# At each seam of a two-block transformer kernel, TensorE does the third weight slot's first half ahead of the turn of the second token block

## The chip, the cores and the metric

The kernel runs on one core of one Trainium2 chip. The metric is the device time of one execution in microseconds. Before the change the median of three timed runs is 988.63 us (987.84 to 988.88).

## What is computed

A sequence of 256 tokens with a width of 1024 goes through two blocks, all in float32.

The first block adds two branches to its input `x`. The mixer takes `rms_norm(x)` through one wide projection into a gated recurrent branch, a gated linear attention and a block attention, joins them and multiplies by `w_out`; the result is normalised and added. Then comes a gated feed-forward, again normalised and added:

```python
h = rms_norm(x, pre_ffn_norm[l])
f = (jax.nn.silu(h @ w_ffn_gate[l]) * (h @ w_ffn_up[l])) @ w_ffn_down[l]
x = x + rms_norm(f, post_ffn_norm[l])
```

The second block has two layers. Each computes shifts, scales and gates from a condition vector `c`, modulates `x`, mixes it (a short convolution in the first layer, a forgetting attention in the second), and normalises `alpha * x + gate * y` with a layer norm; then it does the same with a gated feed-forward of width 2816:

```python
h = modulate(x, sh2, sc2)
y = swiglu(h, ffn_w_gate[l], ffn_w_up[l], ffn_w_down[l])
x = layer_norm(DEEPNORM_ALPHA * x + g2[:, None, :] * y, ln2_g[l], ln2_b[l])
```

## The kernel before, in words

**Precision.** Every float32 product is made of three products of a reduced type: each weight and each activation is split into a high part (a rounded copy, written by ScalarE, called ACT in the rows) and a low part (value minus high part, written by VectorE, DVE in the rows). TensorE multiplies high by high, low by high and high by low, and adds them in PSUM.

**Weight slots.** The weights come as 146 slots of 1 MB. SP loads slot after slot into four landing places (`load`, L333), each as soon as VectorE is done with the place's last slot. ACT's `high(n)` (L774, work at L779) and VectorE's `low(n)` (L1182, work at L1185) split a slot; TensorE waits for the semaphore `w_lo`, that is for the low part, before it uses a slot.

**Token blocks.** The 256 tokens are two blocks of 128. Between stages a block is normalised, turned by eight TensorE transposes (`turn`, L465, work at L470), and taken out of PSUM by ACT and VectorE together (`take`, L785 and L1191): both scale pairs of features (L797 or L795, L1202 or L1200), ACT writes the high parts (L801), VectorE the low parts (L1207). `take_lo` counts the four pairs of a block.

**Seams.** Where the last product of a stage ends and the next stage begins, `first_slots` (L499) does the first three slots of the new stage in halves by token block, so that the first token block can be worked on while the second is still being normalised. It is called at four seams: into FFN0 (L633), CONV (L644), FFN1 (L667) and FFN2 (L754). A half for the first block (`f_half` with `tb` 0, L388) is 16 matmuls of 256 columns (L399); a half for the second block has 32, since the low weights are multiplied there for both blocks (L401). The first slot's halves wait for the take pair by pair; each half waits for the low part of its slot.

**The order on the other engines.** Every engine runs its own list in the order written, and they meet by semaphores. At the seams into FFN0, FFN1 and FFN2, VectorE makes the low part of the third slot between the sum and the scaling of the second block (L1540 to L1542, L1589 to L1591, L1707 to L1709). At the seam into CONV the addition that releases the turn comes first and the low part of the third slot after it (L1551, L1552). The take of the second block stands behind both, and behind that take stand the splits of the slots that follow.

**Adaptive weights.** During FFN0, CONV, FFN1 and the attention, VectorE also multiplies the weights of the shifts and scales by the condition row (`ada_step`, L1231, work at L1239). POOL loads them (L1743) into two landing places of their own. Around the seam into FFN1 POOL first stores one gate as a row in memory (L1771) and loads it back on all partitions (L1748), and then issues these loads.

**PSUM.** The turn of the second token block writes banks 2 and 3; the third slot's product uses banks 0 and 1, which hold the turn of the first token block until its take is done.

Of the kernel before, what the change touches and what calls it, by code (L numbers as in the profile page):

```python
# [368 lines left out]
def tensor_program(c):  # L369
# [18 lines left out]
    def f_half(name, bank, xs, tb, blocks=2, stage=None):  # L388

        s = at[name]  # L390
        h, tok = s % NHL, slice(tb * P, tb * P + P)
        pe.wait_ge(sig("w_lo"), s + 1)
        for b in range(blocks):
            out = ps[:, bank + b, :].rearrange("p (a n) -> p a n", a=2)
            for k in range(KB):
                w = slice(k * COLS + b * P, k * COLS + b * P + P)
                if stage is not None and b == 0 and k % 2 == 0:
                    pe.wait_ge(sig("take_lo"), 4 * (2 * stage + tb) + k // 2 + 1)
                pe.matmul(out[:, :, tok], hi[:, h, w], xs[:, k, :, tok], start=(tb == 0 and k == 0), stop=False, skip_group_check=True)  # L399
                if tb == NT - 1:  # L400
                    last = pe.matmul(out[:, 0, :], lo[:, h, w], xs[:, k, 0, :], start=False, stop=(k == KB - 1), skip_group_check=True)  # L401
        if tb == NT - 1:
            last.then_inc(sig("w_used"), 1)
# [61 lines left out]
    def turn(stage, source, tb):  # L465
        for first in range(2):
            for p in (first, first + 2):
                for k in range(2):
                    feature = (2 * p + k) * P
                    tr = pe.transpose(c.turned_pair(stage, tb, p, k), source[:, feature:feature + P], c.ident[:, :])  # L470
            tr.then_inc(sig("turned"), 1)
# [27 lines left out]
    def first_slots(names, banks, xs, stage, ready, value, source):  # L499

        f_half(names[0], banks[0], xs, 0, 2, stage)
        f_half(names[1], banks[1], xs, 0)
        pe.wait_ge(sig(ready), value)
        turn(stage, source, 1)
        f_half(names[2], banks[2], xs, 0)
        f_half(names[0], banks[0], xs, 1, 2, stage)
        f_half(names[1], banks[1], xs, 1)
        f_half(names[2], banks[2], xs, 1)
# [122 lines left out]
    t_half("w_out768", 0, xs_b, 6, 1, False, True)  # L631

    first_slots(("gate0.0", "up0.0", "gate0.1"), (4, 6, 0), c.x_of[0], FFN0, "normed", 4, c.scr[1])  # L633
    feed_forward(0)
    down_half(0, TURNS - 3, 0)
# [6 lines left out]
    down_half(0, TURNS - 1, 1)  # L642

    first_slots(("c0", "v0", "b0"), (4, 6, 0), xs_a, CONV, "x_added", 4, c.x_res[:, 1, :])  # L644
    names = list(CONV_BANK)
    for n in range(3, 12):
# [18 lines left out]

    pe.wait_ge(sig("f_sum"), SUM["b3"])
    first_slots(("gate1.0", "up1.0", "gate1.1"), (4, 6, 0), c.x_of[1], FFN1, "normed", 6, c.scr[1])  # L667
    feed_forward(1)
    down_half(1, TURNS - 3, 0)
# [1263 lines left out]
```

## Time and profile before

| | us |
|---|---|
| median of three timed runs | 988.63 |
| the profiled execution's own time | 985.77 |
| its span, first to last instruction | 984.5 |
| TensorE (PE) busy | 911.0 |
| VectorE (DVE) busy | 738.2 |
| ScalarE (ACT) busy | 487.0 |
| mean granted TensorE clock | 0.975 |

The profile shows one execution. Busy time is the time in which an engine has an instruction at work; weight loads of TensorE (PEld) run beside its matmuls (PE). A granted clock of 1.00 is TensorE's full clock of 2.4 GHz, 0.50 its other level of 1.2 GHz; a value between the two is a mean over the stretch.

### The profile page before, as it was taken

Reading aid. Unit: us, or ns where it says so; the run is one execution under the profiler, and the core shown is the slowest. Engines: PE = TensorE matmul, PEld = TensorE weight load, DVE = VectorE, ACT = ScalarE, POOL = GpSimd, SP = SyncE. Lnnn points to the kernel's source line nnn. Section 1 sums busy time; section 2 is a strip of 40 time slices with the busy share of each in tenths; the row PEclk is TensorE's granted clock in tenths of the full one; section 3 lists DMA queues with packets and bytes.
Section 4 is the critical chain, followed back from the end, with each engine's and each line's share of the span. In section 5 each row is a group of like instructions: output and inputs, shape, how many; then the busy total and the mean of one; then the engine's idle time right before and its main releaser. Section 6 shows DMA issues by size and latency. Waiting matters only on the chain.

```text
span 984.5 us, 12841 instructions
## 1 busy us (share of the span) xinstructions
PE 911.0 (93%) x5152; PEld 781.8 (79%) x5152; DVE 738.2 (75%) x978; ACT 487.0 (49%) x641; POOL 67.9 (7%) x140
## 2 busy tenths in 40 slices
PE   3899988999999899998999999999999599999996
PEld 2799868888887788878788887777877488888885
DVE  4666566978887689976899887878785769665565
ACT  3687545545444545454444445465563445444451
POOL 4000001100000010001000000010000000000000
PEclk9999999999999999998999999999999789999999
DMA  5435547887888787545898877355646466747421
GB/s 205 186 130 174 207 157 276 308 335 301 338 300 177 273 293 263 214 171 205 346 328 313 333 298 291 129 153 195 229 157 240 160 251 183 271 171 256 171 86 43
DMA packets 33163, 224.43 MB, mean 228 GB/s; under 512 B 3840, under 2 KB 4368, under 8 KB 7120
## 3 DMA queue, kind: packets, MB, share of 16 engines
q1 hardware_dynamic: 22208, 155.33, 43.5%
q0 software_dynamic: 10576, 67.92, 19.3%
q8 instruction: 41, 0.67, 0.3%
q10 hardware_dynamic: 320, 0.37, 0.1%
q14 instruction: 18, 0.15, 0.1%
HBM read 222.54 MB, written 1.06 MB: 227 GB/s over the span
## 4 chain that ended last, share of the span: by engine, by line
PE 59%; DVE 18%; DMA 7%; ACT 7%; issue 6%; POOL 2%; SPq 0%; ACTq 0%; DVEq 0%; POOLq 0%
PE ps L383 19%; PE ps L413 17%; PE ps L382 8%; DVE lo L1185 5%; PE ps L435 4%; DMA landing<-in_ada 4%; DVE landing L1239 3%; ACT hi L779 3%; DMA landing<-in_weights 2%; PE ps L399 2%; PE ps L479 1%; PE ps L385 1%; DMA gate_rows<-ada_cols 1%; PE ps L470 1%; DVE work L1274 1%
## 5 line engine op out<-in xcount | busy, mean ns | idle before, releaser
L1185 DVE TENSOR_TENSOR lo<-landing,hi 128x2048 fp32r<-128x2048 f32 x146 | 331.7, 2288 | 61.3 <-ACT hi L779 61.1
L383 PE MATMUL ps<-xs_a,hi 128*128 128x512 f32 x816 | 283.2, 397 | 3.7 <-DVE lo L1185 3.7
L779 ACT ACTIVATE hi<-landing 128x2048 fp32r<-128x2048 f32 x146 | 275.7, 1906 | 11.0 <-DMA landing<-in_weights 9.3
L382 PE MATMUL ps<-xs_a,lo 128*128 128x256 f32 x714 | 199.1, 279 | 0.0
L383 PEld LDWEIGHTS ps<-xs_a,hi 128*128 128x128 f32 x816 | 147.7, 188 | 33.9 <-issue 5.7
L1239 DVE SCALAR_TENSOR_TENSOR landing<-landing,work 128x1024 f32<-128x1024 f32 x112 | 132.4, 1220 | 18.5 <-DMA landing<-in_ada 18.5
L413 PE MATMUL ps<-hi,xs_b 128*128 128x512 f32 x480 | 136.3, 395 | 6.9 <-DVE xs_b L1368 3.4
L382 PEld LDWEIGHTS ps<-xs_a,lo 128*128 128x128 f32 x714 | 134.6, 189 | 4.6
L383 PE MATMUL ps<-xs_b,hi 128*128 128x512 f32 x368 | 127.8, 397 | 1.4 <-DVE lo L1185 1.4
L413 PEld LDWEIGHTS ps<-hi,xs_b 128*128 128x128 f32 x480 | 90.1, 190 | 27.4 <-DVE xs_b L1368 4.3
L382 PE MATMUL ps<-xs_b,lo 128*128 128x256 f32 x322 | 89.8, 279 | 0.0
L413 PE MATMUL ps<-hi,xs_a 128*128 128x512 f32 x304 | 85.9, 397 | 1.9 <-DVE lo L1185 1.2
L889 ACT ACTIVATE half<-ps 128x512 f32<-128x512 f32 x33 | 19.7, 597 | 120.1 <-PE ps L383 112.2
L383 PEld LDWEIGHTS ps<-xs_b,hi 128*128 128x128 f32 x368 | 66.6, 188 | 15.1 <-issue 2.4
L413 PE MATMUL ps<-lo,xs_b 128*128 128x512 f32 x240 | 75.1, 395 | 0.0
L413 PEld LDWEIGHTS ps<-hi,xs_a 128*128 128x128 f32 x304 | 57.3, 191 | 15.2 <-issue 2.3
L399 PE MATMUL ps<-xs_a,hi 128*128 128x256 f32 x320 | 63.4, 302 | 4.9 <-DVE lo L1185 4.1
L1353 DVE TENSOR_TENSOR work<-ps,half 128x512 f32<-128x512 f32 x33 | 22.8, 690 | 54.5 <-ACT half L889 54.5
L382 PEld LDWEIGHTS ps<-xs_b,lo 128*128 128x128 f32 x322 | 60.7, 189 | 2.1
L399 PEld LDWEIGHTS ps<-xs_a,hi 128*128 128x128 f32 x320 | 54.3, 209 | 6.8 <-DVE lo L1185 4.8
L1743 POOL DMA_DIRECT2D landing<-in_ada x56 | 29.9, 534 | 428.8 <-DVE landing L1239 428.8
L413 PEld LDWEIGHTS ps<-lo,xs_b 128*128 128x128 f32 x240 | 45.9, 191 | 9.9
(259 smaller groups left out, 1164.0 us busy)
## 6 DMA issues: line engine op xcount, KB each, us to landing
landing<-in_weights SPq DMA_DIRECT2D x146, 1024.0 KB, 5.5
landing<-in_ada POOLq DMA_DIRECT2D x56, 1024.0 KB, 5.1
work<-gate_rows POOLq DMA_DIRECT2D x4, 512.0 KB, 8.3
work<-in_ln_g POOLq DMA_DIRECT2D x4, 512.0 KB, 5.5
work<-in_ln_b POOLq DMA_DIRECT2D x4, 512.0 KB, 8.4
x_res<-in_x SPq DMA_DIRECT2D x2, 512.0 KB, 4.8
work<-in_moba_bias POOLq DMA_DIRECT2D x1, 1024.0 KB, 5.1
out<-x_res SPq DMA_DIRECT2D x4, 256.0 KB, 2.1
```

Source lines behind the costliest of these rows:

```text
L382: pe.matmul(out[:, 0:S], lo[:, h, w], xs[:, k, 0, :], start=False, stop=False)
L383: last = pe.matmul(out, hi[:, h, w], xs[:, k, :, :].rearrange("p a n -> p (a n)"), start=(k == 0), stop=(k == KB - 1))
L385: pe.matmul(out[:, 0:S], lo[:, h, w], xs[:, k, 0, :], start=False, stop=False)
L399: pe.matmul(out[:, :, tok], hi[:, h, w], xs[:, k, :, tok], start=(tb == 0 and k == 0), stop=False, skip_group_check=True)
L413: last = pe.matmul(ps[:, base + 2 * tb + side, :], xs[:, k0 + k, xpart, tok], w, start=first and k == 0 and xpart == 0 and wpart is hi, st ...
L435: last = pe.matmul(out, weights, xs[:, k, xpart, :], start=(k == 0 and n == 0), stop=(k == KB - 1 and n == 2))
L779: act.activation(c.hi[:, n % NHL, :], c.raw[:, place, :], ACT.Copy).then_inc(sig("w_hi"), 1)
L889: act.activation(half[:, 0, :, :], ps[:, bank:bank + 2, S:2 * S], ACT.Copy).then_inc(sig("gate_low"), 1)
L1185: dve.tensor_tensor(c.lo[:, h, :], c.raw[:, place, :], c.hi[:, h, :].bitcast(F32), ALU.subtract).then_inc(sig("w_lo"), 1)
L1239: dve.scalar_tensor_tensor(w, w, 1.0, c.c_row, ALU.mult, ALU.mult, accum_out=total[:, 2 * part + b:2 * part + b + 1]).then_inc(sig("ada_mu ...
L1353: dve.tensor_tensor(c.gg[:, 0, :, :], ps[:, bank:bank + 2, 0:S], half[:, 0, :, :], ALU.add).then_inc(sig("gate_sum"), 1)
L1743: pool.dma_start(c.ada_raw[:, place, :].rearrange("p (k n) -> p k n", k=2), t["ada"][q].rearrange("p (k n) -> p k n", k=2)).then_inc(sig(f ...
```

## The change

In `first_slots` one line moves up by two: the half of the third slot for the first token block is now issued ahead of the wait for the second block's normalisation and ahead of the turn. All four seams call this function. Nothing changes on the other engines.

```diff
         f_half(names[0], banks[0], xs, 0, 2, stage)
         f_half(names[1], banks[1], xs, 0)
+        f_half(names[2], banks[2], xs, 0)
         pe.wait_ge(sig(ready), value)
         turn(stage, source, 1)
-        f_half(names[2], banks[2], xs, 0)
         f_half(names[0], banks[0], xs, 1, 2, stage)
         f_half(names[1], banks[1], xs, 1)
         f_half(names[2], banks[2], xs, 1)
```

## Rows read from the trace of the kernel before

**Rows 1.** The page: TensorE's busy time, and the chain that ended last, by engine

```profile
PE 911.0 (93%) x5152; PEld 781.8 (79%) x5152; DVE 738.2 (75%) x978; ACT 487.0 (49%) x641; POOL 67.9 (7%) x140
...
PE 59%; DVE 18%; DMA 7%; ACT 7%; issue 6%; POOL 2%; SPq 0%; ACTq 0%; DVEq 0%; POOLq 0%
```

**Rows 2.** Timeline, seam into FFN0: start, us, engine, line, operands, count [idle before <- releaser]

```profile
142.29 3.99 PE L399 MATMUL ps<-xs_a,hi 128*128 128x256 f32 x32
...
147.06 2.28 DVE L1185 TENSOR_TENSOR lo<-landing,hi 128x2048 fp32r<-128x2048 f32 x1
...
150.92 1.97 PE L470 MATMUL ps<-masks,work 128*128 128x128 f32 x8 [4.64 <-DVE work L1261]
...
152.99 0.63 ACT L795 ACTIVATE half<-ps,cols 128x128 f32<-128x128 f32 x2 [4.66 <-PE ps L470]
...
155.08 0.76 DVE L1207 TENSOR_TENSOR xs_a<-half,xs_a 128x256 fp32r<-128x256 f32 x2 [0.37 <-ACT xs_a L801]
155.19 0.19 PEld L401 LDWEIGHTS ps<-xs_a,lo 128*128 128x128 f32 x1
```

**Rows 3.** Timeline, seam into CONV

```profile
342.28 3.71 PE L399 MATMUL ps<-xs_a,hi 128*128 128x256 f32 x28 [0.41 <-DVE xs_a L1207]
...
346.54 2.29 DVE L1185 TENSOR_TENSOR lo<-landing,hi 128x2048 fp32r<-128x2048 f32 x1
...
346.68 1.09 PE L470 MATMUL ps<-masks,x_res 128*128 128x128 f32 x8 [0.68 <-DVE x_res L1257]
...
347.87 0.81 ACT L797 ACTIVATE half<-ps,ada_cols 128x128 f32<-128x128 f32 x2 [2.99 <-PE ps L470]
...
348.88 2.30 PE L399 MATMUL ps<-xs_a,hi 128*128 128x256 f32 x17 [1.11 <-DVE lo L1185]
```

**Rows 4.** Timeline, seam into FFN1

```profile
438.18 3.71 PE L399 MATMUL ps<-xs_a,hi 128*128 128x256 f32 x28 [0.42 <-DVE xs_a L1207]
...
440.97 2.28 DVE L1185 TENSOR_TENSOR lo<-landing,hi 128x2048 fp32r<-128x2048 f32 x1
...
445.49 1.97 PE L470 MATMUL ps<-masks,work 128*128 128x128 f32 x8 [3.59 <-DVE work L1282]
...
447.11 3.98 PE L399 MATMUL ps<-xs_a,hi 128*128 128x256 f32 x17
447.55 0.81 ACT L797 ACTIVATE half<-ps,folded 128x128 f32<-128x128 f32 x2 [5.22 <-PE ps L470]
...
450.00 0.76 DVE L1207 TENSOR_TENSOR xs_a<-half,xs_a 128x256 fp32r<-128x256 f32 x2 [0.55 <-ACT xs_a L801]
```

**Rows 5.** Timeline, FFN1 after the seam: POOL's loads, VectorE's products, TensorE's next stop

```profile
455.89 1.05 POOL L1743 DMA_DIRECT2D landing<-in_ada  x2
...
466.80 1.23 DVE L1239 SCALAR_TENSOR_TENSOR landing<-landing,work 128x1024 f32<-128x1024 f32 x1 [1.40 <-DMA landing<-in_ada]
...
469.84 0.73 PE L413 MATMUL ps<-hi,xs_b 128*128 128x512 f32 x2 [1.76 <-DVE work L1353]
```

**Rows 6.** Timeline, seam into FFN2

```profile
782.90 3.98 PE L399 MATMUL ps<-xs_b,hi 128*128 128x256 f32 x32
...
785.76 2.28 DVE L1185 TENSOR_TENSOR lo<-landing,hi 128x2048 fp32r<-128x2048 f32 x1
...
789.91 1.97 PE L470 MATMUL ps<-masks,work 128*128 128x128 f32 x8 [3.03 <-DVE work L1282]
...
795.10 0.33 PEld L401 LDWEIGHTS ps<-xs_b,lo 128*128 128x128 f32 x1
```

**Rows 7.** Windows: stretch, us, busy of each engine (instructions), PEclk, DMA share, GB/s

```profile
146.00:151.00 5.00, 0.36 (x4) 0.16 (x3) 4.10 (x3) 1.15 (x2) 2.50 (x4) 0.96 0.17 26
352.00:430.00 78.00, 77.81 (x451) 68.08 (x450) 70.53 (x92) 34.01 (x31) 1.59 (x3) 1.00 0.72 269
444.00:446.00 2.00, 0.51 (x3) 0.52 (x4) 1.38 (x2) 0.00 (x0) 0.94 (x1) 0.54 0.73 213
788.00:789.00 1.00, 0.00 (x0) 0.00 (x0) 0.20 (x2) 0.00 (x0) 0.92 (x3) 0.95 0.00 0
```

## The prediction

> **What bounds the kernel now.** I read the page first: busy time by engine, then the chain of waits. TensorE is busy 93% of the span and holds 59% of the chain [rows 1], so a seam is worth what it moves on TensorE. I then went through the four calls of `first_slots` by the timeline, in order of time. At the seams into FFN0, FFN1 and FFN2 the reader sees the same picture: the two first halves end, TensorE stands still for 4.64, 3.59 and 3.03 us, and the turn of the second token block ends the stop, released by the normalised block (L1261 or L1282) [rows 2, 4, 6]. At the seam into CONV there are two short stops instead: 0.68 us before the turn, then 1.11 us before the third half, which waits for the low part of its weights (L1185) [rows 3]. So the diff looks as if it filled three long stops with work. Two things decide whether it does: when the third slot's low part is ready, and what covers ACT's and VectorE's take after the turn once the third half no longer stands there. The granted clock, read last by windows, sets the price of both [rows 7].
>
> **The change part by part.** No instruction is added or removed. Per seam, 16 matmuls (one half of one slot) go ahead of a wait and 8 transposes. One matmul of a half takes 3.98/17 = 0.234 us at half clock [rows 4] and some 0.118 us at full clock (32 in 3.99 us, with the drain of the last [rows 2]): a half costs 1.9 or 3.74 us. A turn takes 1.97 us at half clock [rows 2] and 1.09 us at full clock [rows 3]. ACT's first scaling starts 2.07 us after a turn's start at half clock (150.92 to 152.99 [rows 2], 445.49 to 447.55 [rows 4]) and 1.19 us at full clock (346.68 to 347.87 [rows 3]). The last low part then ends 2.85 us after ACT's start without shift (155.08 + 0.76 - 152.99 [rows 2]) and 3.21 us with it (450.00 + 0.76 - 447.55 [rows 4]). The second half of the first slot needs these parts pair by pair. Its first block has 16 matmuls, 1.9 us, of which 0.47 come after the last pair.
>
> *FFN0.* The third slot's low part stands on VectorE ahead of the normalisation that releases the turn, and ends at 147.06 + 2.28 = 149.34 [rows 2]. So the half starts 3.1 us after TensorE stopped, not at once, and ends at 151.28 at full clock: the turn comes 0.36 us later than before. Then ACT at 152.47, last low part 155.32, first block done 155.8. Before it was done at about 157.0 (second half from 155.1 on, 16 x 0.118 [rows 2]): a gain of 1.2. If the clock falls in the 3.1 us, the half ends at 153.13, the turn's take at 153.13 + 2.07 + 2.85 = 158.05, the block at 158.5: a loss of 1.5, and up to 0.7 more for matmuls still at half clock. In the profiled execution the clock fell here only about 4.3 us after the stop (146 to 151 shows 0.96, that is 0.4 us at half [rows 7]), so I lean to held, three to one: 0.75 x -1.2 + 0.25 x 2.0 = -0.4.
>
> *CONV.* Here the low part of b0 stands on VectorE behind the addition that releases the turn; it starts at 346.54 and the half at 348.88 [rows 3]. The turn, which ran at 346.68, is now queued behind that wait. Behind the turn wait ACT's and VectorE's take, and behind these on both engines the high and low part of c1 and all that follows; SP's next loads wait for those low parts. TensorE needs c1 only some 11 us later, and all of it moves with TensorE, so only the path through the take counts. At full clock: half to 350.77, turn, ACT at 351.96, last low part 355.17, block done 355.65. Before, the second half followed the third without a stop, from 350.77 to 352.67. Loss 3.0. At half clock: half to 352.62, last low part 352.62 + 2.07 + 3.21 = 357.90, block 358.4: loss 5.7, and 2.3 more if the half clock lasts as in FFN1, where it began at 444.2 and the 17 matmuls up to 451.1 still ran at 0.234 [rows 4, 7], and takes some 20 further matmuls at 0.117 extra. TensorE now stops for 2.89 us (345.99 to 348.88), where it had run the turn within that time at full clock. After the FFN1 and FFN2 halves the clock fell 2.3 and 2.0 us after the stop (441.89 to 444.16, 786.88 to 788.9 [rows 4, 6, 7]), at FFN0 4.3. Even odds, 3.0 against 6.0: +4.5.
>
> *FFN1.* The low part ends at 443.25, so the half runs from 443.3 to 445.2, inside the stop; the turn starts at 445.49 as before, now after a stop of 1.4 and one of 0.3 us and so at full clock. ACT 446.68, last low part 449.89, block 450.36; before about 452.65 (second half from 450.7, the first few still slow [rows 4]). That is 2.3 us. It does not stay: TensorE's next wait is for a gate sum that VectorE makes after two products of adaptive weights, which waited for their transfer until 466.80; TensorE stood 1.76 us there [rows 5]. That transfer was issued by POOL at 455.89, after a chain of a store and a row load that the seam doesn't touch. So TensorE arrives 2.3 us earlier and waits 4.0. Bounds: -0.8, if the weight transfers in the same full queues move earlier with VectorE's low parts (the take ends 0.87 us earlier) and free the landing by as much; +1.7, if the clock falls in a wait of 4.0 us (it did in 3.03 and 3.59) and some 3.4 us of down matmuls run at half speed. I take +0.3.
>
> *FFN2.* Low part done 788.04, half 788.09 to 789.98, so the turn is 0.07 us later, at full clock. ACT 791.17, last low part 794.38, block 794.85; before about 797.15 (from 795.10, first ones slow [rows 6]): a gain of 2.3. The chain behind it starts from TensorE's own end of that slot, so it keeps the gain. But in an execution in which the old 3.03 us stop leaves the clock up, the old order has the turn at 789.91, half after it to 792.7, while its take gives the first pair at about 792.6 as well: nothing to gain. Bounds -2.3 and 0; half of it: -1.2.
>
> The Trainium skill warns against idle gaps between bursts of matmuls, since the clock drops to half in them (TensorE: Matmul & The Clock Gate, Why this matters for your kernels). The rows agree at 444 and 789. Taken as "what shortens a stop keeps the clock, what lengthens one loses it", it gives -1.2, +6.0, 0.3, -2.3: a sum of +2.8 beside mine.
>
> **Sum.** -0.4 + 4.5 + 0.3 - 1.2 = +3.2 us. Against the profiled execution's own 985.77 us that is 989.0. That execution ran 2.9 us under the median of the three timed runs, 988.63; forecast on these: 991.8 us. TensorE is busy from 352 to 430 but for 0.2 us [rows 7], so the loss at CONV has nowhere to be given back.
>
> **Rivals.**
> A. The clock holds in all four seams: the half in the stop is enough activity, and 2.89 us at CONV is bridged, as 4.3 us were at FFN0. Then -1.2 + 3.0 + 0 - 2.3 = -0.5: 988.1 us, not slower. It decides at one point: whether the half of b0 runs at 0.118 or 0.234 us a matmul. For it: 0.68 + 1.11 us at CONV leave the clock up, and three of four stops get shorter. Against it: falls 2.0 and 2.3 us after the stop. Chance 0.20.
> B. The landing in FFN1 is not fixed, and the 2.3 us count. With the rest as forecast: 3.2 - 0.3 - 2.3 = +0.6, 989.2 us. Against it: POOL's issue at 455.89 hangs on nothing of the seam. Chance 0.13.
> C. The half clock takes hold: CONV +8.0, FFN0 +2.2, FFN1 +1.7, FFN2 0 sum to 11.9; with two of these, typically CONV and FFN1, +8.0 - 0.4 + 1.7 - 1.2 = +8.1: 996.7 us. Chance 0.12.
> That the order would not change can't be: TensorE's instructions run in the order written.
>
> **How the numbers follow.** Forecast 0.55, A 0.20, B 0.13, C 0.12. About 0.2%, 2.0 us, is what a measurement of this kernel can tell. Forecast and C are slower (0.67); A and B lie mostly within, with 0.07 and 0.03 of them beyond it on the fast side: faster 0.10, same 0.23. The range runs from 988.4 (B whole, the upper part of A) to 996.2 (part of C). The likeliest case alone: 990.6 to 994.5.
>
> **What would show it.** Right: at CONV a stop of about 2.9 us before the third half, then the turn, and a new stop of 1.9 us or more before the second half, ended by VectorE's low part (L1207); the stop before the turn nearly gone at FFN1 and FFN2; in FFN1 the wait for the gate sum grown from 1.76 to about 4 us; third halves starting right after their low parts. Wrong: a third half at FFN0 that starts at the end of the second; a second half at CONV that follows within 1 us of the turn; a gate sum in FFN1 that comes earlier by the same 2.3 us. The prediction falls if CONV costs under 2 us, or if FFN0, FFN1 and FFN2 together give back over 3.

## The result, and the profile after

The changed kernel takes 995.1 us (median of 12 runs, 988.68 to 1000.26), the kernel before beside it 987.57 us (12 runs, 981.65 to 999.04). The ratio is 1.0078, 95% interval 1.0053 to 1.0102: 7.7 us slower. Measured once more (g1, below), the same pair gave 1.0050 (1.0017 to 1.0083), 4.9 us. The direction is as forecast; the forecast of 3.2 us is about half of the middle of the two, and 995.1 us lie above the 990.6 to 994.5 that the prediction called likeliest.

The profiled execution of the changed kernel took 988.68 us, the fastest of its twelve (mean granted clock 0.980, against 0.975 over the twelve), so its trace shows where time went and not all of it. The page after, answering to [rows 1]:

```profile
PE 911.0 (92%) x5152; PEld 780.1 (79%) x5152; DVE 738.0 (75%) x978; ACT 487.0 (49%) x641; POOL 67.6 (7%) x140
...
PE 67%; DVE 14%; ACT 8%; DMA 6%; issue 5%; POOL 1%; SPq 0%; ACTq 0%; DVEq 0%; POOLq 0%
```

TensorE has the same work and stands still longer. What it stood for, by the view of its waits (us in total, times, longest):

```profile
PE ps L470 <- DVE work L1282: 13.5, 3, 11.3
PE ps L399 <- DVE lo L1185: 11.3, 5, 3.0
...
PE ps L399 <- DVE xs_a L1207: 6.4, 6, 1.8
PE ps L413 <- DVE work L1353: 3.4, 3, 2.0
...
PE ps L470 <- DVE work L1261: 2.3, 1, 2.3
...
PE ps L399 <- DVE xs_b L1207: 1.8, 1, 1.8
```

The same view of the kernel before:

```profile
PE ps L470 <- DVE work L1282: 20.2, 5, 11.3
...
PE ps L470 <- DVE work L1261: 7.0, 2, 4.6
...
PE ps L399 <- DVE lo L1185: 4.1, 2, 3.0
...
PE ps L399 <- DVE xs_a L1207: 0.8, 2, 0.4
```

The waits ahead of the turns (L1282, L1261) went down; those ahead of the halves came in their place: 7.2 us more for low parts of weights (L1185) and 7.4 us more for the take (L1207). Of the five waits for a low part four are those of the third halves at the seams; the fifth is in the first product of the mixer. Three seams of the timeline show the pattern. FFN0, to be held against [rows 2]:

```profile
145.76 2.28 DVE L1185 TENSOR_TENSOR lo<-landing,hi 128x2048 fp32r<-128x2048 f32 x1
...
148.10 3.25 PE L399 MATMUL ps<-xs_a,hi 128*128 128x256 f32 x16 [2.89 <-DVE lo L1185]
...
151.14 1.55 PE L470 MATMUL ps<-masks,work 128*128 128x128 f32 x8
...
154.32 0.36 PE L399 MATMUL ps<-xs_a,hi 128*128 128x256 f32 x1 [1.63 <-DVE xs_a L1207]
```

CONV, against [rows 3]:

```profile
343.93 2.29 DVE L1185 TENSOR_TENSOR lo<-landing,hi 128x2048 fp32r<-128x2048 f32 x1
...
346.27 3.41 PE L399 MATMUL ps<-xs_a,hi 128*128 128x256 f32 x16 [2.88 <-DVE lo L1185]
...
349.48 1.38 PE L470 MATMUL ps<-masks,x_res 128*128 128x128 f32 x8
...
352.67 0.36 PE L399 MATMUL ps<-xs_a,hi 128*128 128x256 f32 x1 [1.81 <-DVE xs_a L1207]
```

FFN1, against [rows 4, 5], with the wait for the gate sum (made by VectorE, L1353) behind it:

```profile
446.31 2.17 PE L399 MATMUL ps<-xs_a,hi 128*128 128x256 f32 x16 [1.41 <-DVE lo L1185]
...
448.49 1.09 PE L470 MATMUL ps<-masks,work 128*128 128x128 f32 x8
...
451.39 0.36 PE L399 MATMUL ps<-xs_a,hi 128*128 128x256 f32 x1 [1.81 <-DVE xs_a L1207]
...
472.48 0.76 PE L413 MATMUL ps<-hi,xs_b 128*128 128x512 f32 x2 [1.99 <-DVE work L1353]
```

Each seam reads the same way: a stop until the low part is ready, the third half, the turn, and a stop of 1.6 to 1.8 us in which ACT and VectorE do the take and TensorE has nothing. FFN2 repeats FFN1 (third half 793.05 after 1.21 us, turn 795.06 at 1.03 us, stop 1.81 us), against [rows 6]. In [rows 2 to 4, 6] the third half filled that last stop.

The windows add what the rows can't show. Here are the second halves (96 matmuls) at CONV and at FFN1 of the changed kernel (columns as in [rows 7]):

```profile
352.86:365.99 13.13, 13.13 (x97) 12.92 (x97) 9.81 (x13) 7.42 (x8) 0.53 (x1) 0.87 0.74 273
451.58:464.84 13.26, 13.23 (x97) 13.03 (x97) 7.95 (x8) 7.94 (x9) 1.60 (x3) 0.87 0.48 134
```

and the same work in the kernel before:

```profile
351.00:362.50 11.50, 11.50 (x98) 11.50 (x97) 7.34 (x10) 7.14 (x7) 0.53 (x1) 1.00 0.99 375
450.80:462.40 11.60, 11.60 (x98) 11.60 (x97) 7.17 (x5) 6.60 (x6) 1.60 (x3) 0.99 0.54 153
```

After the stop for the take the clock is at its lower level for part of them, 1.6 us lost each time. In the old order a fall came before the turn and struck a turn and a third half; in the new one it can also come behind the turn and strike the 96.

### The profile page after: what moved, and what is told of

It reads as the page before. It is cut to its first block, busy times and chain, and to the rows that moved or that the text cites. A ratio compares the mean times of both kernels' runs of the same rounds, so it can differ in the third digit from the quotient of the medians.

```text
span 987.4 us, 12841 instructions
## 1 busy us (share of the span) xinstructions
PE 911.0 (92%) x5152; PEld 780.1 (79%) x5152; DVE 738.0 (75%) x978; ACT 487.0 (49%) x641; POOL 67.6 (7%) x140
## 4 chain that ended last, share of the span: by engine, by line
PE 67%; DVE 14%; ACT 8%; DMA 6%; issue 5%; POOL 1%; SPq 0%; ACTq 0%; DVEq 0%; POOLq 0%
PE ps L383 23%; PE ps L413 18%; PE ps L382 10%; PE ps L435 4%; DVE lo L1185 4%; ACT hi L779 3%; PE ps L399 3%; DMA landing<-in_weights 2%; DMA landing<-in_ada 2%; DVE landing L1239 2%; PE ps L385 1%; DMA gate_rows<-ada_cols 1%; PE ps L401 1%; PE ps L479 1%; PE ps L470 1%
## 5 line engine op out<-in xcount | busy, mean ns | idle before, releaser
L1185 DVE TENSOR_TENSOR lo<-landing,hi 128x2048 fp32r<-128x2048 f32 x146 | 331.6, 2286 | 62.3 <-ACT hi L779 62.1
L399 PE MATMUL ps<-xs_a,hi 128*128 128x256 f32 x320 | 67.7, 312 | 16.6 <-DVE lo L1185 10.1
L399 PEld LDWEIGHTS ps<-xs_a,hi 128*128 128x128 f32 x320 | 56.4, 214 | 20.5 <-DVE lo L1185 11.2
L1353 DVE TENSOR_TENSOR work<-ps,half 128x512 f32<-128x512 f32 x33 | 22.8, 690 | 54.2 <-ACT half L889 54.1
```

The lines of the kernel that those rows point to most:

```text
L1185: dve.tensor_tensor(c.lo[:, h, :], c.raw[:, place, :], c.hi[:, h, :].bitcast(F32), ALU.subtract).then_inc(sig("w_lo"), 1)
L1353: dve.tensor_tensor(c.gg[:, 0, :, :], ps[:, bank:bank + 2, 0:S], half[:, 0, :, :], ALU.add).then_inc(sig("gate_sum"), 1)
```

## The experiments

Twelve kernels in three groups of four (e, g, h); those of a group share a chip and the runs of the kernel before.

| kernel | us, median | ratio to before | 95% interval | in us |
|---|---|---|---|---|
| e1_conv_only | 988.17 | 1.0045 | 1.0020 to 1.0070 | +4.4 |
| e2_ffn_only | 986.33 | 1.0010 | 0.9976 to 1.0043 | +1.0 |
| e3_before_fill | 986.80 | 1.0032 | 1.0009 to 1.0055 | +3.1 |
| e4_after_fill | 989.29 | 1.0063 | 1.0037 to 1.0089 | +6.2 |
| g1_change_again | 986.88 | 1.0050 | 1.0017 to 1.0083 | +4.9 |
| g2_high_wait | 978.51 | 0.9971 | 0.9939 to 1.0003 | -2.9 |
| g3_high_wait_loads | 980.15 | 0.9979 | 0.9952 to 1.0007 | -2.1 |
| g4_loads_only | 982.14 | 0.9988 | 0.9965 to 1.0012 | -1.2 |
| h1_old_order_high_wait | 979.45 | 0.9947 | 0.9920 to 0.9973 | -5.2 |
| h3_high_wait_seams | 981.36 | 0.9974 | 0.9948 to 1.0001 | -2.6 |
| h2_combined | 977.15 | 0.9922 | 0.9892 to 0.9952 | -7.7 |
| h4_ffn2_only | 983.55 | 0.9999 | 0.9970 to 1.0028 | -0.1 |

The medians of the kernel before were 983.43 (e), 982.66 (g) and 983.55 us (h); the last column is the ratio less one, times that. A second yardstick is the length of a seam in the profiled executions: from the start of the first block's turn to the start of the last matmul of the second halves (L401).

| us | before | after | g1 | e1 | e2 | e3 | e4 | g2 | g3 | g4 | h1 | h3 | h2 | h4 |
|---|---|---|---|---|---|---|---|---|---|---|---|---|---|---|
| FFN0 | 29.57 | 29.32 | 29.07 | 28.54 | 29.30 | 28.24 | 27.76 | 30.20 | 28.70 | 29.61 | 29.61 | 30.76 | 28.13 | 28.81 |
| CONV | 24.70 | 30.78 | 29.23 | 27.88 | 26.20 | 26.19 | 27.89 | 24.77 | 24.77 | 24.70 | 24.68 | 26.26 | 24.68 | 24.70 |
| FFN1 | 29.08 | 28.50 | 28.49 | 28.95 | 27.02 | 27.02 | 27.02 | 28.51 | 28.87 | 28.86 | 28.16 | 28.52 | 26.64 | 29.02 |
| FFN2 | 30.08 | 28.04 | 28.03 | 30.01 | 27.41 | 27.79 | 27.04 | 28.43 | 28.76 | 27.93 | 27.85 | 28.21 | 27.69 | 28.06 |

The old order stands, for example, at FFN0 in before, e1, g4 and h4, the new one in after, g1 and e2.

### Which seam costs

```diff
+        early = stage in (CONV,)        # e2: (FFN0, FFN1, FFN2)
...
+        if early:
+            f_half(names[2], banks[2], xs, 0)
         pe.wait_ge(sig(ready), value)
         turn(stage, source, 1)
-        f_half(names[2], banks[2], xs, 0)
+        if not early:
+            f_half(names[2], banks[2], xs, 0)
```

> The third half goes ahead of the turn at the seam into CONV alone; the other three seams are as before. Theory (the loss sits at CONV, where the half waits 2.9 us for its low part, the turn waits behind it and nothing covers the take): 5 to 8 us slower than before, the whole of the measured loss or a little more. Rival (the loss is spread over the four seams, or sits in the wait in FFN1): 2 to 3 us slower.

> The third half goes ahead of the turn at FFN0, FFN1 and FFN2; CONV is as before. Theory: 0 to 4 us faster than before, FFN2 giving about 2, FFN0 about 1, FFN1 nothing since the transfer of the adaptive weights ends its next wait. Rival (these seams lose too): 3 to 6 us slower.

CONV alone costs 4.4 us (2.0 to 6.9), between the theory (5 to 8) and the rival (2 to 3), and its interval reaches both. The other three together cost 1.0, with an interval from -2.4 to +4.2: neither the gain of the theory nor the loss of the rival is shown. Their sum, 5.4, lies between the two measurements of the whole change. CONV in e1, where the clock held:

```profile
345.05 2.18 PE L399 MATMUL ps<-xs_a,hi 128*128 128x256 f32 x16 [2.88 <-DVE lo L1189]
347.07 1.04 PE L470 MATMUL ps<-masks,x_res 128*128 128x128 f32 x8
349.91 0.36 PE L399 MATMUL ps<-xs_a,hi 128*128 128x256 f32 x1 [1.81 <-DVE xs_a L1211]
```

Stops of 2.88 and 1.81 us, no half clock, and a seam of 27.88 us: 3.2 over the old 24.70. In the changed kernel's own 30.78 the clock fell shortly behind each of the same two stops: the half took 3.41 us where it takes 2.18 here, and the second halves are those at 0.87 above.

### Is it the clock alone?

Both kernels put matmuls of a zero weight into the stops (they add nothing to the sums): e3 into the old order, 24, 16 and 12 of them before the turns of FFN0, FFN1 and FFN2; e4 into the new one, 16 and 14 ahead of the third half at FFN0 and CONV and 9 behind each turn. ACT writes the zero weight with two further instructions, which the cut leaves out; the last line shown is e3's.

```diff
+    def fill(n, bank, xs, stage):
...
+        for _ in range(n):
+            pe.matmul(out[:, :, 0:P], c.minus_f[:, 0:P], xs[:, 0, :, 0:P], start=False, stop=False, skip_group_check=True)
...
+        fill({FFN0: 24, CONV: 0, FFN1: 16, FFN2: 12}[stage], banks[0], xs, stage)
```

> The old order, with 24, 16 and 12 matmuls by zero weights (they add zero to a bank in use) put into the stops before the turn at FFN0, FFN1 and FFN2. Theory (at these seams the change works through the granted clock alone, not through the order): the clock stays at 1.00 through the three seams, the turn's matmul row takes 1.1 us for 1.97, and the kernel is 2 to 5 us faster than before, at least as good as the change at the same three seams. Rival (the order itself gains): no gain, within 1 us of before.

> The changed order at all four seams, with matmuls by zero weights in its stops: 16 and 14 ahead of the third half at FFN0 and CONV, 9 after every turn. Theory (of the loss, 3 us at CONV are the order's and the rest is the half clock): the clock stays at 1.00 at the four seams, and the kernel is within 2 us of before, so 6 to 9 us faster than the change. Rival (the loss is all order): 6 to 8 us slower than before, as the change.

Both expectations of the clock theory fell: e3 is 3.1 us slower instead of 2 to 5 faster, e4 6.2 us slower instead of within 2. The time of e4 is that of its rival (all order, 6 to 8); e3's rival (within 1 us) fell too. The filling did its work inside the seams it stood in: in e4 the second halves at CONV run at full clock (11.56 us at 1.00, below), and e3 shortens FFN0, FFN1 and FFN2 by 1.3, 2.1 and 2.3 us.

```profile
350.42:361.98 11.56, 11.53 (x96) 11.32 (x96) 9.55 (x13) 7.42 (x8) 0.53 (x1) 1.00 0.93 356
```

But CONV in e4 is still 3.2 us longer than in the kernel before (27.89 to 24.70): at full clock the order itself costs that. And what e3 saved was given back. This is its wait for the gate sums, the longest that of FFN1 (3.2 in total and 1.8 at most before):

```profile
PE ps L413 <- DVE work L1363: 6.6, 3, 5.1
```

The stretch from the end of the FFN1 seam to the next turn took 171.40 us before and 175.88 in e3, CONV lost the clock with the order untouched (26.19), and in the attention it met another such fall (see the last section). With e4 it is alike: its four seams together are 3.7 us shorter than those of the kernel before, yet it is 6.2 us slower. In its profiled execution FFN1 gave its saving back (173.55 us to the next turn, from 171.40), and the attention ran in part at half clock. So the time can't be read off the seams alone, and what remains of e4's loss beyond CONV's 3.2 stays open.

### Is it the wait for the low part?

A half for the first token block reads the high weights alone (L399), but waits for the low part. g2 and h1 let it wait for the high part, g2 in the new order and h1 in the old; h3 is g2 with the mixer's half left as it was.

```diff
-        pe.wait_ge(sig("w_lo"), s + 1)
+        pe.wait_ge(sig("w_lo" if tb == NT - 1 else "w_hi"), s + 1)
```

> The changed kernel as it is, on one chip with the three runs beside it, for its time, its share at half clock and its seams in a second execution. Theory (3 us at CONV by the order, 1 to 3 more there by the half clock, FFN0 and FFN1 about nothing, FFN2 2 us back when the old order would have lost the clock): 3 to 7 us slower than before; the seam into CONV from the turn of the first block to the end of the halves takes 28 to 31 us for 24.7 in the profile of before. Rival (the loss lies outside the seams): the four seams sum to less than 2 us over before.

> The change, but a half for the first token block, which multiplies the high part of the weights alone, waits for the high part (ACT) and not for the low part (VectorE). So the third half starts at the end of the second at all seams and the turn at CONV is 1.2 us late, not 4. Theory (the wait for the low part made the change lose): the third half at CONV starts without a stop, the seam into CONV takes 24 to 25.5 us again, and the kernel is 2 to 4 us faster than before. Rival (what costs is that the take after the turn has nothing beside it any more): 2 to 5 us slower than before, with a stop of nearly 2 us after each turn.

> The old order, but every half for the first token block (also the one in the first product of the mixer) waits for the high part of its slot instead of the low part, which it does not read. Theory: once that wait is gone the place of the third half is nearly free, since it then covers the take after the turn in the old order and the stop before it in the new one. Then this kernel lies about 2 us below the kernel before, most of it in the mixer, and within 2 us of the changed kernel with the same wait, which measured 0.9971. Rival: with a third half that can start at once, the new order is the better one; then this kernel is within 1 us of the kernel before and 2 us or more above the changed kernel with the same wait.

> The change, and at the seams alone the halves of the first token block wait for the high part; the half in the first product of the mixer waits for the low part, as in the kernel before. Theory (the wait for the low part is what makes the change slow at CONV): no stop of 2.9 us ahead of the third half at CONV, the span from the first turn to the end of the seam there near 24.8 us as in the old order, and the time within 2 us of the kernel before, 4 us or more below the changed kernel. Rival (the take without cover is what counts, wherever the half starts): 3 us or more above the kernel before.

CONV in h3:

```profile
341.04 5.63 PE L399 MATMUL ps<-xs_a,hi 128*128 128x256 f32 x44 [0.41 <-DVE xs_a L1207]
...
345.29 2.28 DVE L1185 TENSOR_TENSOR lo<-landing,hi 128x2048 fp32r<-128x2048 f32 x1
...
346.51 1.03 PE L470 MATMUL ps<-masks,x_res 128*128 128x128 f32 x8
...
349.36 0.36 PE L399 MATMUL ps<-xs_a,hi 128*128 128x256 f32 x1 [1.81 <-DVE xs_a L1207]
```

The third half now follows the first two without a stop, 44 matmuls in a row, and ends before the low part (345.29 + 2.28) that it waited for in the changed kernel. The stop for the take is as long as in the changed kernel, 1.81 us, yet the kernel measures 2.6 us under the kernel before (5.1 under to 0.1 over) instead of 5 to 8 above it. The rival, 3 us or more above because of the uncovered take, fell; the wait for the low part is shown as the main cause. At CONV g2 and g3, the two executions whose clock held, take 24.77 us, against 27.88 with the wait (e1) and 24.70 in the old order; so without the wait the order costs next to nothing there. In h3 the clock fell behind the stop (second halves 13.06 us) and the seam took 26.26, not the 24.8 expected. g1 (+4.9 us, 3 to 7 expected; 29.23 us at CONV, 28 to 31 expected) and g2 (2.9 us faster, 6.0 faster to 0.3 slower, 2 to 4 faster expected) came out as their theories had it.

h1 tells what the order is worth without that wait. It is 5.2 us faster than before, more than the 2 us expected; its rival (within 1 us of the kernel before) fell. In the new order the same edit gave 2.9 us (g2); the two differ by 2.4 us, and each is uncertain by about 3, so it stays open whether one order is better there, and whether the uncovered take has a share in the loss. Nothing speaks for the new one. Part of h1's gain lies outside the seams, in the first product of the mixer. Before:

```profile
17.41 3.71 PE L399 MATMUL ps<-xs_a,hi 128*128 128x256 f32 x16 [2.96 <-DVE lo L1185]
20.95 1.04 PE L470 MATMUL ps<-masks,work 128*128 128x128 f32 x8
```

and in h1:

```profile
14.94 3.78 PE L399 MATMUL ps<-xs_a,hi 128*128 128x256 f32 x16 [0.61 <-ACT hi L779]
18.52 1.08 PE L470 MATMUL ps<-masks,work 128*128 128x128 f32 x8
```

### The wait behind FFN1, and FFN2 by itself

g3 is g2, and g4 the kernel before, with POOL's first two loads of adaptive weights issued ahead of the store and reload of the gate row. h4 has the change at FFN2 alone, by the same edit as e1.

```diff
         for q in ada:
-            ada_load(q)
+            if n != 1 or q >= ADA_AT[FFN1] + 2:
+                ada_load(q)
...
+    ada_load(ADA_AT[FFN1])
+    ada_load(ADA_AT[FFN1] + 1)
```

> As the run with the wait for the high part, and POOL issues FFN1's first two loads of adaptive weights ahead of the store and load of the gate row. Theory (in FFN1 the transfer takes back what the seam saves): TensorE's wait for the gate sum after the seam falls from 2 to 4 us to under 1, FFN1 keeps its 2 us, and the kernel is 4 to 7 us faster than before. Rival (FFN1's saving is lost for another reason): as the run without the loads, within 1 us.

> The kernel before, with FFN1's first two loads of adaptive weights ahead of the gate row and nothing else. Theory (the old order reaches the gate sum late enough that the transfer costs it only part of 1.76 us): 0.5 to 1.5 us faster than before, the wait 0.7 us as at FFN0 and FFN2. Rival (the loads alone carry the gain of the run that has both): 3 us faster or more.

> The change at the seam into FFN2 alone, with the waits of the kernel before. Theory (the seam gains 2 us where the old order loses the clock in its stop, and keeps it): 1 to 2.5 us below the kernel before, and the span from the first turn to the end of the seam near 28.0 instead of 30.1 us. Rival (the shorter seam is waited for later): no difference, within 0.5 us.

None of the three can be told from its neighbour by time: g4 -1.2 us (-3.4 to +1.2), g3 against g2 +0.8, h4 -0.1 (-3.0 to +2.8). So g3's 4 to 7 us fell, g4's middle lies in the 0.5 to 1.5 expected, and h4's middle is its rival's. The loads did what they were meant to: in g3 and g4 no wait for a gate sum is longer than 0.7 us (1.8 before). But in g3 TensorE then stood 2.03 us at a later weight slot, 36 us behind the turn. In the profile h4's seam is 28.06 us, against 30.08 in the kernel before; but g4, in the old order, had 27.93 in an execution whose clock held through the stop and the turn (1.10 us) and fell only in the third half, beside the take. So the new order at FFN2 gains only where the old one would have lost the clock in its stop; the time of h4 neither shows nor excludes that gain.

### A version that beats both

h2 is made of the parts that helped: the high wait, the loads first, the old order everywhere but at FFN2, and filling (24 and 16 before the turns of FFN0 and FFN1, 9 behind that of FFN2). The cut shows the part in `first_slots`.

```diff
+        if stage == FFN2:
+            f_half(names[2], banks[2], xs, 0)
+        fill({FFN0: 24, CONV: 0, FFN1: 16, FFN2: 0}[stage], banks[0], xs, stage)
         pe.wait_ge(sig(ready), value)
         turn(stage, source, 1)
-        f_half(names[2], banks[2], xs, 0)
+        if stage == FFN2:
+            fill(9, banks[0], xs, stage)
+        else:
+            f_half(names[2], banks[2], xs, 0)
```

> A version meant to beat both: halves of the first block wait for the high part; the first two loads of adaptive weights in FFN1 are issued ahead of the stored gate row; CONV in the old order; FFN2 in the new order with 9 matmuls on a zero weight after its turn; 24 and 16 such matmuls before the turn at FFN0 and FFN1, which stay in the old order. If the gains of the parts add (high wait 2 to 3, loads first 1, FFN2 in the new order 2 to 3, no half clock at FFN0 and FFN1 1 to 2) it is 4 to 7 us below the kernel before. Rival (what a seam saves is waited for later, or the clock falls elsewhere): 2 to 3 us below, no more than the high wait alone.

It measured 977.15 us, ratio 0.9922 (0.9892 to 0.9952): 7.7 us under the kernel before, a little more than the 4 to 7 expected. In the profiled executions the mixer's first product ends 2.6 us earlier, FFN0, FFN1 and FFN2 are shorter by 1.4, 2.4 and 2.4 us, and FFN1 gives more than its own back before the attention (175.34 us to the next turn, from 171.40). With the high wait alone (h1) the interval reaches to 7.9 us faster, so how much the other parts add is not settled by time. The mean granted clock of its nine executions is 0.985, of h1's twelve 0.978 and of the kernel before beside them 0.977: some of its gain goes with less time at half clock; which of its parts brought that is not shown.

## Why the prediction was right in direction, and small in size

**The third half waits for its low part.** Right at all four seams: stops of 2.89, 2.88, 1.41 and 1.21 us, where 3.1, 2.9, 1.4 and 1.2 were worked out.

**The take loses its cover.** Right: a stop of 1.6 to 1.8 us behind each turn, where 1.9 or more was expected at CONV.

**CONV, +4.5.** Right: the seams of after, g1 and e1 are 6.1, 4.5 and 3.2 us longer than the 24.70 of before, 4.6 in the mean, and e1 alone costs 4.4 by time. The two branches (3.0 at full clock, 5.7 to 6 with a fall) are e1 and after. Rival A needed the clock to hold in all four seams. At CONV the half ran at full clock in g1 and e1 (2.17 and 2.18 us) and not in the changed kernel (3.41); at FFN0 it held in none of the three below. In e4 the filling kept the clock up in and behind the stops of all four: CONV costs 3.2 there, as in A (3.0), FFN0 and FFN2 save more than in A (1.8 and 3.0 us against 1.2 and 2.3), and the kernel is still 6.2 us slower.

**FFN0, -0.4.** Too favourable. The prediction knew two cases: the clock holds and the half takes 1.9 us, or it falls in the stop. A third came: the clock held through the stop and fell behind it, in the half or near its end. The 16 matmuls took 3.25, 3.32 and 2.65 us in after, e2 and g1, each partly at half clock, and in the changed kernel the granted clock was 1.00 from 145.20 to 148.80 us and 0.50 from there to 152.20. The seam is 29.23 us in the mean of these three and 29.13 in four old ones (before, e1, g4, h4): nothing gained.

**FFN1, +0.3.** The mechanism is right in two of three executions: what the seam saves, the gate sum takes back. The wait ended 24.35 us after the turn before [rows 4, 5], and 23.99 us after it in the changed kernel. In e2, whose seam is 2.06 us shorter, that wait grew to 3.4 us, near the 4 expected; in the changed kernel it was 1.99. In g1 the wait ended 22.26 us after the turn and was 0.27 us long: the sum came 2.1 us earlier, which the prediction had named as a sign against itself (2.3). But the assumption that TensorE stays at full clock behind the turn failed in two of three executions (second halves 13.03 us instead of 11.32), so the seam saved 0.6 and not 2.3. From the first turn to the key turn of the attention the three took 200.39 us in the mean (199.39 to 200.95), against 200.48 before: nothing lost or gained. Rival B, that the 2.3 us count, has g1 for it and the other two against it; none of the three kept more than 1.1 us.

**FFN2, -1.2.** As bounded: -2.0 against an old execution that lost the clock (before, e1), nothing against one that kept it through the stop (g4). Mean of after, g1, e2 and h4 against mean of these three: 27.89 - 29.34 = -1.5.

**The sum.** The terms so measured, 0.1 + 4.6 - 0.1 - 1.5, give +3.1 us, beside 3.2 forecast. That they agree so well is in part luck: FFN0 came out 0.5 us worse, FFN1 and FFN2 together 0.7 us better. And the whole change measured 4.9 and 7.7. So what fell short is the sum: it was worked out from one execution's stops at the four seams, and 1.8 to 4.6 us of the loss lie in none of its terms (the interval of the second measurement, 1.7 to 8.2 us, reaches 3.1; that of the first, 5.2 to 10.1, does not). Where they lie stays open. That it is half clock elsewhere is not borne out: the mean granted clock was 0.978 in the twelve executions of g1 and 0.977 in those of the kernel before beside them. The twelve of the first measurement ranged from 988.68 us at 0.980 to 1000.26 at 0.970 (mean 0.975); of the kernel before beside them only the times are known, but for the profiled execution's 0.975. Rival C (+8.1, half clock at CONV and FFN1) is the nearest to the 7.7 by time. No profiled execution shows it: CONV cost 6.1 at most against its 8.0, and the seam at FFN1 became shorter. The direction held because the largest term, CONV, rests on the order of two instructions on VectorE (L1551, L1552), which no clock changes.

The rule on idle gaps that the prediction weighed (the Trainium skill, TensorE: Matmul & The Clock Gate, Why this matters for your kernels), read as there, made +2.8 of it. No run separates that from +3.2. What the runs add is that it would not have explained the loss: e3 shortened the gaps and was slower, and h3 kept the gap behind the turn and was not slower.

## What to carry to other kernels

Work moved into a stop fills it only from the moment its own inputs are ready, and it uncovers the place that it came from: write down both stops, before and after, for every place the code is called from. If the moved work waits for more than it reads, mend the wait first; here that one edit made up for the whole loss of the new order and gave 5.2 us in the old one. And follow a saved microsecond to the next wait that hangs on something else (here a transfer) before it is counted.

## What the runs showed of the hardware

A wait of about 1.1 us in the attention (TensorE at L706, near 737 us) leaves the clock up in some executions and not in others, with either order: the clock fell behind that wait in six of the fourteen profiled ones. Here are 12 us from the same point on in the kernel before and in h1, where TensorE gets through 61 matmuls in the one and 34 in the other:

```profile
738.00:750.00 12.00, 12.00 (x61) 8.82 (x62) 9.27 (x26) 7.23 (x21) 0.00 (x0) 1.00 0.34 132
```

```profile
734.20:746.20 12.00, 12.00 (x34) 7.74 (x34) 6.30 (x26) 6.28 (x18) 0.00 (x0) 0.57 0.36 134
```

The stage around it takes 129.96 us in the one and 133.50 in the other. A single profiled execution can carry such 3.5 us either way, as much as the whole forecast here.

A small transfer can be slow: in the kernel before, a store of a gate as a row, 4 KB, took 11.5 us from issue to landing (median of four), longer than a load of that row to all partitions, 512 KB, with 8.3. From the page and the view of the DMA issues of the kernel before (count, KB each, median us):

```profile
work<-gate_rows POOLq DMA_DIRECT2D x4, 512.0 KB, 8.3
gate_rows<-ada_cols POOLq DMA_DIRECT2D x4, 4.0 KB, 11.5
```
